# A decoder block on one core: the first input tile issued by ScalarE's queue, the second by SyncE's

## The chip, the cores and the metric

The kernel runs on one core of a Trainium2 chip. A core has TensorE (PE in the profile, its weight loads PEld), VectorE (DVE), ScalarE (ACT), GpSimd (POOL) and SyncE (SP), each with its own instruction stream; they meet through semaphores. SyncE and ScalarE issue DMAs, each into its own queue: in the profile q1 is the queue that SyncE feeds and q10 the one that ScalarE feeds. The metric is the device time of one execution in microseconds (us); lower is better.

## What is computed

One layer of a hybrid decoder on 256 tokens of width 1024: RMSNorm and one wide input projection, from which attention (8 heads of 64) and a causal depthwise convolution branch take their inputs, gates that merge the two, an output projection, a residual, then a squared-ReLU MLP of width 4096 with residual and a last RMSNorm. Cut to its core:

```python
h = rmsnorm(x, g_mix[l])                      # x: (1, 256, 1024) float32
proj = h @ w_in[l]                            # q, k, v, conv input u, two gates
o = moba_attention(q, k, v)                   # 256 tokens are one block: causal attention
cz = conformer_conv(u + b_glu, w_dw, ...)     # GLU, 31 taps, LayerNorm, swish
merged = sigmoid(ga) * (o @ w_attn_up[l]) + sigmoid(gc) * (cz @ w_conv_pw[l] + b_conv_pw[l])
x = x + merged @ w_out[l]
h = rmsnorm(x, g_ffn[l])
x = x + square(relu(h @ w_ff1[l])) @ w_ff2[l]
return rmsnorm(x, g_final)
```

The change concerns the first few microseconds: how x, the gain g_mix and the first weights come in.

## The kernel before

ScalarE makes the high parts (`w_hi`, `a_hi`), VectorE the low ones (`w_lo`, `a_lo`). Weights come in units of 512 rows by 512 columns (1 MB) into four slots of `raw`; the first four units come in smaller pieces, so that work can begin on a part.

Each engine has one program, written by hand, in which the order of the lines is the order of the instructions. What matters of each for the change:

SyncE (line 369 on) issues both tiles of x (lines 382 and 383), then the pieces of the first weights: two of 128 KB (line 385), then pieces of 128 and 256 KB (line 379), and later whole units (line 374). None of these first issues waits for anything.

ScalarE (line 458 on) issues the rows of g_mix (line 459) and of four small vectors (b_dw, ln_g, ln_b and g_ffn, line 462); the small rows lie in parts of the tile `o_t`. It then loads a function table and makes a first sigmoid (line 474), copies the transposed g_mix out of PSUM (line 481), and scales the transposed chunks of x by it into `a_hi` (line 486), with casts of weights in between (lines 489, 470, 494).

VectorE casts the first two weight pieces (line 798), then makes `a_lo` (line 803) and `w_lo`.

TensorE (line 1132 on) starts with `WARM` = 7 matmuls on a tile of zeros (line 1169), whose results are not used. Then it transposes, in this order, the rows of g_mix, the eight chunks of tile 0, the eight chunks of tile 1, and the rows of the small vectors (all with the helper at line 1134). Each waits for its own load:

```python
1171  pe.wait_ge(ident_made, 1)
1172  pe.wait_ge(gmix_full, 16)
1173  transpose(ps[:, SB0, 0:KD], gmix_rows).then_inc(gmix_tr, 1)
1174  for t in range(TT):
1175      pe.wait_ge(x_full[t], 16)
1176      for k in range(KD):
1177          last = transpose(x_chunk(k)[:, t * P:t * P + P], res[:, t, k * P:k * P + P])
...
1182  pe.wait_ge(vec_full, 16 * 4)
```

The first real matmuls (line 1189, low-part products line 1200) follow; from 18.4 us on come the units of the projection with lines 1140, 1141 and 1142, and so on to the end.

Of the kernel before, what the change touches and what calls it, by code (L numbers as in the profile page):

```python
# [8 lines left out]
TT = T // P  # L9
# [92 lines left out]
def build(nc, x, g_mix, w_in, b_glu, w_dw, b_dw, ln_g, ln_b, w_conv_pw, b_conv_pw,  # L102
# [5 lines left out]
    x_v = x.rearrange("b (t p) d -> p (b t) d", p=P)  # L108
# [8 lines left out]
    def unit_source(n):  # L117

        if n < U_ATTN:
            b, half = divmod(n, 2)  # L120
            rows = win_v[:, HK * half:HK * half + HK]
            return rows[:, :, ORDER[b] * W:ORDER[b] * W + W]
        if n < U_OUT:
            v = wattn_v if n < U_CONV else wconv_v
            col = (n - U_ATTN) % 2
            return v[:, :, col * W:col * W + W]
        if n < U_FF:
            half, col = divmod(n - U_OUT, 2)
            return wout_v[:, HK * half:HK * half + HK, col * W:col * W + W]
        return wff1_v[:, HK * (n - U_FF):HK * (n - U_FF) + HK, 0:W]  # L130

    def glu_source(n, part):

        b, half = divmod(n, 2)
        col = (ORDER[0] + part) * W + b * W // 2
        return win_v[:, HK * half:HK * half + HK, col:col + W // 2]

    with ExitStack() as ctx:
        def sb(name, shape, dt=F32):
            return ctx.enter_context(nc.sbuf_tensor(name, shape, dt))  # L140

        def sem(name):
            return ctx.enter_context(nc.semaphore(name))
# [11 lines left out]
        res = sb("res", [P, TT, D])  # L155
# [90 lines left out]
        x_full = [sem(f"x_full{t}") for t in range(TT)]  # L246
# [121 lines left out]
        @block.sync  # L368
        def _(sp):
            def load(n, source):  # L370

                if n >= SLOTS:
                    sp.wait_ge(lo_made, n - SLOTS + 1)
                sp.dma_start(raw[:, n % SLOTS], source).then_inc(raw_full[n % SLOTS], 16)

            def load_halves(n, rows, full):

                for part in range(2):
                    sp.dma_start(raw[:, n, rows, part * W // 2:(part + 1) * W // 2],
                                 glu_source(n, part)[:, rows]).then_inc(full, 16)  # L380

            for t in range(TT):
                sp.dma_start(res[:, t], x_v[:, t]).then_inc(x_full[t], 16)
            for part in range(2):
                sp.dma_start(raw[:, 0, 0, part * W // 2:(part + 1) * W // 2],
                             glu_source(0, part)[:, 0]).then_inc(first_parts[part], 16)
            load_halves(0, slice(1, 2), first_full)
            load_halves(0, slice(2, HK), raw_full[0])
            load_halves(1, slice(0, 2), second_full)
            load_halves(1, slice(2, HK), raw_full[1])  # L390
            load_halves(2, slice(0, 2), third_full)
            load_halves(2, slice(2, HK), raw_full[2])
            sp.dma_start(glu_bc, b_glu.to_broadcast([P, D])).then_inc(glu_full, 16)
            for rows in (slice(0, DW_ROWS), slice(DW_ROWS, TAPS * CC)):
                sp.dma_start(dw_rows[rows], w_dw.rearrange("l j (c p) -> (l j c) p", p=P)[rows]).then_inc(dw_full, 16)
            load_halves(3, slice(0, 2), fourth_full)
            load_halves(3, slice(2, HK), raw_full[3])
            for n in range(4, U_LOOP):
                load(n, unit_source(n))
                if n == 8:  # L400
                    sp.dma_start(bias_bc[:], b_conv_pw.to_broadcast([P, D])).then_inc(bias_full, 16)
                if n == U_LOOP - 1:

                    sp.wait_ge(bias_set, 2 * TT)
                    sp.dma_start(gfin_bc[:], g_final.rearrange("(a d) -> a d", a=1).to_broadcast([P, D])).then_inc(bc_full, 16)
            with sp.Fori(0, FB - 1) as i:
                for j in range(4):
                    if j < 2:
                        source = wff1_v[:, HK * j:HK * j + HK, bass.ds(i * W + W, W)]
                    else:  # L410
                        source = wff2_v[bass.ds(i, 1), :, :, (j - 2) * W:(j - 1) * W].rearrange("f p c n -> p (f c) n")

                    sp.wait_ge(lo_made, i * 4 + (U_LOOP + j - SLOTS + 1))
                    sp.dma_start(raw[:, j], source).then_inc(raw_full[j], 16)
            for j in range(2):
                load(U_LAST + j, wff2_v[FB - 1, :, :, j * W:j * W + W])
            for count, (t, low, high) in enumerate(SCALED):

                sp.wait_ge(out_made, count + 1)
                sp.dma_start(out_v[:, t, low:high], res[:, t, low:high]).then_inc(stored, 16)  # L420
            sp.wait_ge(stored, 16 * (TT + len(SCALED)))
# [34 lines left out]

        @block.scalar
        def _(act):
            act.dma_start(gmix_rows, g_mix.rearrange("l (c p) -> (l c) p", p=P)).then_inc(gmix_full, 16)
            for row, v in ((V_BDW, b_dw), (V_LNG, ln_g), (V_LNB, ln_b), (V_GFFN, g_ffn)):  # L460
                rows = v.shape[1] // P
# [1040 lines left out]
```

## Time and profile before

| what | us |
|---|---|
| median of 3 runs | 347.45 (347.12 to 347.56) |
| the profiled execution | 347.64 |
| its span, first to last instruction | 346.0 |
| TensorE busy in it | 339.8 |
| VectorE busy | 248.0 |
| ScalarE busy | 201.3 |

The profile is one execution. The page gives busy times and the chain of work that ended last; answers of the trace give, for a stretch, the instructions in order of time, the waits and who ended them, the DMA queues' packets, and for a line that issues DMAs the time from issue to landing. Times are counted from the span's start. A "q" behind an engine's name stands for its sequencer, which issues DMAs.

### The profile page before, as it was taken

Reading aid. Unit: us, or ns where it says so; the run is one execution under the profiler, and the core shown is the slowest. Engines: PE = TensorE matmul, PEld = TensorE weight load, DVE = VectorE, ACT = ScalarE, POOL = GpSimd, SP = SyncE. Lnnn points to the kernel's source line nnn. Section 1 sums busy time; section 2 is a strip of 40 time slices with the busy share of each in tenths; the row PEclk is TensorE's granted clock in tenths of the full one; section 3 lists DMA queues with packets and bytes.
Section 4 is the critical chain, followed back from the end, with each engine's and each line's share of the span. In section 5 each row is a group of like instructions: output and inputs, shape, how many; then the busy total and the mean of one; then the engine's idle time right before and its main releaser. Section 6 shows DMA issues by size and latency. Waiting matters only on the chain.

```text
span 346.0 us, 4628 instructions
## 1 busy us (share of the span) xinstructions
PE 339.8 (98%) x1732; PEld 286.9 (83%) x1732; DVE 248.0 (72%) x302; ACT 201.3 (58%) x257; POOL 10.7 (3%) x19
## 2 busy tenths in 40 slices
PE   8999999999999999999999999999999999999994
PEld 5888888888878888888888888888888888889883
DVE  2988999999999899946766648637476384663823
ACT  4958898789888476344864427334364253551443
POOL 1000010010000300000000000000000000000000
PEclk9999999999999999999999999999999999999999
DMA  8999579989573727792436671935719357260003
GB/s 275 358 381 390 186 196 245 242 213 296 147 245 129 276 80 242 229 318 94 151 121 244 225 253 31 336 126 183 263 47 331 145 159 246 80 242 0 0 0 121
DMA packets 35422, 67.90 MB, mean 196 GB/s; under 512 B 1465, under 2 KB 6097, under 8 KB 35409
## 3 DMA queue, kind: packets, MB, share of 16 engines
q1 hardware_dynamic: 34200, 64.08, 54.6%
q0 software_dynamic: 864, 3.15, 5.0%
q10 hardware_dynamic: 344, 0.49, 0.4%
q8 instruction: 9, 0.15, 0.2%
q14 instruction: 5, 0.03, 0.0%
HBM read 63.52 MB, written 1.05 MB: 187 GB/s over the span
## 4 chain that ended last, share of the span: by engine, by line
PE 98%; DVE 0%; issue 0%; DVEq 0%; ACT 0%
PE ps L1140 19%; PE ps L1141 19%; PE ps L1142 19%; PE ps L1420 17%; PE ps L1428 9%; PE ps L1298 4%; PE ps L1134 3%; PE ps L1305 2%; PE ps L1189 2%; PE ps L1200 1%; PE ps L1169 1%; PE ps L1244 1%; PE ps L1264 1%; PE ps L1381 1%; PE ps L1472 0%; PE ps L1471 0%
## 5 line engine op out<-in xcount | busy, mean ns | idle before, releaser
L1140 PE MATMUL ps<-w_hi,a_both 128*128 128x512 f32 x240 | 94.2, 392 | 0.0
L1141 PE MATMUL ps<-w_hi,a_both 128*128 128x512 f32 x240 | 93.5, 390 | 0.0
L1142 PE MATMUL ps<-w_lo,a_both 128*128 128x512 f32 x240 | 93.4, 389 | 0.0
L1075 DVE TENSOR_TENSOR w_lo<-raw,w_hi 128x2048 fp32r<-128x2048 f32 x28 | 63.5, 2287 | 6.2 <-ACT w_hi L733 6.2
L470 ACT CAST w_hi<-raw 128x2048 fp32r<-128x2048 f32 (+1 forms) x30 | 53.7, 1799 | 21.0 <-PE ps L1142 18.4
L784 DVE TENSOR_TENSOR w_lo<-raw,w_hi 128x2048 fp32r<-128x2048 f32 x26 | 59.2, 2281 | 3.5 <-ACT w_hi L470 3.5
L1420 PE MATMUL ps<-b_both,w_hi 128*128 128x512 f32 x256 | 61.3, 390 | 0.0
L733 ACT CAST w_hi<-raw 128x2048 fp32r<-128x2048 f32 x28 | 52.9, 1915 | 7.5 <-PE ps L1142 7.5
L1420 PEld LDWEIGHTS ps<-b_both,w_hi 128*128 128x128 f32 x256 | 47.4, 188 | 9.4
L1142 PEld LDWEIGHTS ps<-w_lo,a_both 128*128 128x128 f32 x240 | 45.0, 188 | 9.4
L1140 PEld LDWEIGHTS ps<-w_hi,a_both 128*128 128x128 f32 x240 | 45.1, 188 | 9.2 <-issue 0.2
L1141 PEld LDWEIGHTS ps<-w_hi,a_both 128*128 128x128 f32 x240 | 45.1, 188 | 8.9
L1054 DVE TENSOR_TENSOR nat<-ps,nat 128x512 f32<-128x512 f32 x16 | 11.1, 692 | 40.6 <-ACT nat L711 40.6
L711 ACT COPY nat<-ps 128x512 f32<-128x512 f32 x16 | 9.4, 587 | 52.9 <-PE ps L1428 52.8
L862 DVE SCALAR_TENSOR_TENSOR conv<-z,dw,conv 128x256 f32<-128x256 f32 x92 | 37.4, 473 | 0.0
L1428 PEld LDWEIGHTS ps<-b_both,w_lo 128*128 128x128 f32 x256 | 33.0, 191 | 1.3
L1428 PE MATMUL ps<-b_both,w_lo 128*128 128x256 f32 x256 | 33.4, 283 | 0.0
L717 ACT CAST a_both<-nat 128x1024 fp32r<-128x1024 f32 x7 | 7.3, 1049 | 21.8 <-PE ps L1142 21.6
L1067 DVE TENSOR_TENSOR a_both<-nat,a_both 128x1024 fp32r<-128x1024 f32 x7 | 8.6, 1224 | 14.1 <-ACT a_both L717 14.1
L1140 PE MATMUL ps<-w_hi,b_both 128*128 128x512 f32 x44 | 17.3, 393 | 0.0
L1142 PE MATMUL ps<-w_lo,b_both 128*128 128x512 f32 x44 | 17.1, 389 | 0.0
L1141 PE MATMUL ps<-w_hi,b_both 128*128 128x512 f32 x44 | 17.1, 389 | 0.0
(161 smaller groups left out, 318.8 us busy)
## 6 DMA issues: line engine op xcount, KB each, us to landing
raw<-in_w_ff_dram SPq DMA_DIRECT2D x32, 1024.0 KB, 5.5
raw<-in_w_in_dram SPq DMA_DIRECT2D x14, 1024.0 KB, 7.6
raw<-in_w_out_dram SPq DMA_DIRECT2D x4, 1024.0 KB, 5.1
raw<-in_w_in_dram SPq DMA_DIRECT2D x14, 256.0 KB, 6.2
silu_x<-gates POOLq DMA_DIRECT2D x4, 512.0 KB, 6.4
raw<-in_w_attn_up_dram SPq DMA_DIRECT2D x2, 1024.0 KB, 5.3
raw<-in_w_conv_pw_dram SPq DMA_DIRECT2D x2, 1024.0 KB, 4.9
res<-in_x_dram SPq DMA_DIRECT2D x2, 512.0 KB, 3.8
```

Of the source, the lines that this page charges most:

```text
L470: nc.scalar.copy(w_hi[:, n % SLOTS, part], raw[:, n % SLOTS, part]).then_inc(hi_made, 1)
L733: nc.scalar.copy(w_hi[:, slot], raw[:, slot]).then_inc(hi_made, 1)
L784: nc.vector.tensor_tensor(w_lo[:, n % SLOTS], raw[:, n % SLOTS], w_hi[:, n % SLOTS].bitcast(F32), ALU.subtract).then_inc(lo_made, 1)
L862: nc.vector.scalar_tensor_tensor(out=conv[:, c], in0=z[:, c, tap:tap + T], scalar=dw[:, w:w + 1], in1=conv[:, c], op0=ALU.mult, op1=ALU.ad ...
L1054: nc.vector.tensor_tensor(hid[:, pair], ps[:, TB + 2 * half:TB + 2 * half + 2, 0:T], hid[:, pair], ALU.add).then_inc(sum_made, 1)
L1075: nc.vector.tensor_tensor(w_lo[:, slot], raw[:, slot], w_hi[:, slot].bitcast(F32), ALU.subtract).then_inc(lo_made, 1)
L1140: nc.tensor.matmul(dst, lo[:, tok], w_hi[:, slot, k], start=start, stop=False, skip_group_check=seeded)
L1141: nc.tensor.matmul(dst, hi[:, tok], w_hi[:, slot, k], start=False, stop=False, skip_group_check=seeded)
L1142: return nc.tensor.matmul(dst, hi[:, tok], w_lo[:, slot, k], start=False, stop=stop, skip_group_check=seeded)
L1298: nc.tensor.matmul(ps[:, banks[c]], w_hi[:, n % SLOTS, k, cols], a_both[:, kk].rearrange("p a t -> p (a t)"), start=kk == 0, stop=False)
L1420: nc.tensor.matmul(ps[:, TB + c], w_hi[:, slot, k, cols], b_both[:, kk].rearrange("p a t -> p (a t)"), start=kk == 0, stop=False)
L1428: last = nc.tensor.matmul(ps[:, TB + c, 0:T], w_lo[:, slot, k, cols], b_hi[:, kk], start=False, stop=kk == KD - 1)
```

## The change

The load of tile 0 of x moves from SyncE's program to ScalarE's, where it becomes the first instruction, ahead of the loads of g_mix and of the small vectors. SyncE's program begins with tile 1 and goes on with the weights as before. The semaphores, the data and all other lines are the same.

```diff
--- before.py
+++ after.py
@@ -379,8 +379,7 @@
-            for t in range(TT):
-                sp.dma_start(res[:, t], x_v[:, t]).then_inc(x_full[t], 16)
+            sp.dma_start(res[:, 1], x_v[:, 1]).then_inc(x_full[1], 16)
             for part in range(2):
                 sp.dma_start(raw[:, 0, 0, part * W // 2:(part + 1) * W // 2],
                              glu_source(0, part)[:, 0]).then_inc(first_parts[part], 16)
@@ -456,6 +455,7 @@
         @block.scalar
         def _(act):
+            act.dma_start(res[:, 0], x_v[:, 0]).then_inc(x_full[0], 16)
             act.dma_start(gmix_rows, g_mix.rearrange("l (c p) -> (l c) p", p=P)).then_inc(gmix_full, 16)
```

On ScalarE, at the start of its program (o_t with 8 rows is g_mix, with 4 rows b_dw), before (-) and after (+):

```order
-L457 UNCONDITIONAL_BRANCH
+L456 UNCONDITIONAL_BRANCH
+L458 DMA res<-in_x_dram 128x1024
 L459 DMA o_t<-in_g_mix_dram 8x128
 L462 DMA o_t<-in_b_dw_dram 4x128
```

One load of 128 rows by 1024 now stands ahead of the load of g_mix; nothing else of ScalarE moved.

On SyncE, at the start of its program (res is x, raw the weights, gates holds the bias b_glu at first), before (-) and after (+):

```order
 L368 UNCONDITIONAL_BRANCH
-L383 DMA res<-in_x_dram 128x1024 x2
-L385 DMA raw<-in_w_in_dram 128x256 x2
+L382 DMA res<-in_x_dram 128x1024
+L384 DMA raw<-in_w_in_dram 128x256 x2
 L379 DMA raw<-in_w_in_dram 128x256 x2
 L379 DMA raw<-in_w_in_dram 128x2x256 x10
```

One of two x loads is gone ahead of the weights; the order of the rest is as before. The programs of TensorE and VectorE are the same, GpSimd's too.

## Rows read from the trace of the kernel before

**Rows 1.** The page: busy us (share) xinstructions of each engine; chain that ended last.

```profile
PE 339.8 (98%) x1732; PEld 286.9 (83%) x1732; DVE 248.0 (72%) x302; ACT 201.3 (58%) x257; POOL 10.7 (3%) x19
...
PE 98%; DVE 0%; issue 0%; DVEq 0%; ACT 0%
```

**Rows 2.** Waits of PE, whole span: engine line, waited for, us in total, times, longest.

```profile
PE ps L1169 <- DVE zero_b L787: 1.2, 1, 1.2
```

**Rows 3.** Chain that ended last, from the start: start us, us, what.

```profile
1.21 3.17 PE ps L1169 x7
4.37 3.30 PE ps L1134 x18
7.67 2.04 PE ps L1189 x8
...
13.37 1.81 PE ps L1189 x8
```

**Rows 4.** Timeline from 0 to 22 us: start us, us, engine, line, instruction, xcount.

```profile
0.76 0.86 SPq L383 DMA_DIRECT2D res<-in_x_dram  x2
0.76 0.60 ACTq L459 DMA_DIRECT2D o_t<-in_g_mix_dram  x1
...
1.40 0.27 ACTq L462 DMA_DIRECT2D o_t<-in_b_dw_dram  x1
...
1.70 0.31 ACTq L462 DMA_DIRECT2D o_t<-in_ln_g_dram  x1
...
2.73 1.28 ACT L474 ACT_TABLE_LOAD   x1 [2.73 <-issue]
...
4.30 0.18 PEld L1134 LDWEIGHTS ps<-ident,o_t 8*128 8x128 f32 x1 [0.84 <-issue]
...
4.50 2.77 PEld L1134 LDWEIGHTS ps<-ident,res 128*128 128x128 f32 x16
...
5.82 0.71 DVE L798 CAST w_hi<-raw 128x256 fp32r<-128x256 f32 x2 [4.67 <-DMA raw<-in_w_in_dram]
6.79 0.84 ACT L486 ACTIVATE a_both<-ps,gmix 128x256 fp32r<-128x256 f32 x2 [2.01 <-PE ps L1134]
...
7.44 0.23 PE L1134 MATMUL ps<-ident,o_t 20*128 20x20 f32 x1
...
7.61 2.11 PE L1189 MATMUL ps<-w_hi,a_both 128*128 128x512 f32 x8
```

**Rows 5.** DMA packets from 1.7 to 1.85 us: queue, packets, MB, share.

```profile
q10 hardware_dynamic: 16, 0.00, 11.3%
```

**Rows 6.** Line 383's first load (tile 0), issued at 0.76: issue to landing.

```profile
DMA to landing us min/median/max: 3.4/3.4/3.4
```

**Rows 7.** Line 383's second load (tile 1), issued at 1.20: count, issue, landing.

```profile
L383 SPq DMA_DIRECT2D res<-in_x_dram x1: 418/418/418, 1.2 to 1.2; - x1
...
DMA to landing us min/median/max: 4.3/4.3/4.3
```

**Rows 8.** Timeline of PEld from 4.80 to 6.66 us.

```profile
4.78 1.94 PEld L1134 LDWEIGHTS ps<-ident,res 128*128 128x128 f32 x9
```

**Rows 9.** Timeline of PEld from 6.70 to 7.30 us.

```profile
6.48 0.79 PEld L1134 LDWEIGHTS ps<-ident,res 128*128 128x128 f32 x6
```

**Rows 10.** Stretches: busy us (xcount) by engine, then granted clock, DMA share, GB/s.

```profile
4.20:6.68 2.48, 2.48 (x12) 2.35 (x12) 0.59 (x2) 0.19 (x2) 0.00 (x0) 1.00 1.03 352
6.68:7.30 0.62, 0.62 (x8) 0.59 (x6) 0.00 (x0) 0.51 (x2) 0.00 (x0) 1.00 1.06 373
```

**Rows 11.** Line 385's first load (weights), issued at 1.7: issue to landing.

```profile
DMA to landing us min/median/max: 4.1/4.1/4.1
```

**Rows 12.** DMA packets from 4.85 to 5.6 us.

```profile
q10 hardware_dynamic: 24, 0.01, 3.6%
```

**Rows 13.** DMA packets from 1.85 to 3.55 us (all queues that moved any).

```profile
q1 hardware_dynamic: 142, 0.54, 89.3%
```

**Rows 14.** DMA packets from 3.55 to 4.1 us.

```profile
q10 hardware_dynamic: 8, 0.00, 1.6%
```

**Rows 15.** DMA packets from 4.6 to 4.85 us.

```profile
q10 hardware_dynamic: 8, 0.00, 3.6%
```

## The prediction

> **What bounds the kernel now.** I read the page first: TensorE is busy for 339.8 of 346.0 us, and 98% of the chain that ended last is TensorE's own work [rows 1]. Then the waits of TensorE over the whole span: there is one, 1.2 us, and it ends with the memset that feeds the warm-up matmuls [rows 2]. So from 1.2 us on TensorE is never kept waiting in a way that the profile shows. Nothing that merely arrives earlier can shorten this run; what arrives too late lengthens it, and nothing behind takes it back, since no later wait of TensorE exists to absorb a delay. The end of the program (last squares, scaling, stores) follows TensorE's last matmul and moves with it.
>
> The chain of the first 20 us shows the order that matters [rows 3]: seven warm-up matmuls from 1.21, then eighteen transposes from 4.37 (one of the rows of g_mix, sixteen of x, one of the small vectors), then the first real matmuls at 7.67. The timeline shows who feeds them [rows 4]. The gain g_mix is issued at 0.76 on ScalarE's queue, is used by the very first transpose at 4.30, and stands ahead of all sixteen transposes of x in TensorE's program order. Its packets were over quickly: in the stretch from 1.7 to 1.85 us ScalarE's queue (q10) moved 16 small packets [rows 5], which are eight rows with eight completions. It then lay ready for over 2 us. Tile 0 of x landed 3.4 us after its issue at 0.8, so at 4.2 [rows 6], just before its first use at 4.50. Tile 1 landed 4.3 us after 1.2, so at 5.5 [rows 7]; its first transpose is the ninth of sixteen, at 4.50 + 8 x 0.213 = 6.2, which leaves 0.7 us of slack.
>
> One more thing is read from the transposes. Nine weight loads take 1.94 us, steps of 0.213 [rows 8]; six that straddle the end take 0.79 [rows 9], which is one step of 0.21, four of 0.109 and a last load of 0.14. So TensorE runs at 1.2 GHz up to about 6.6 us and at 2.4 GHz after. The granted clock's column reads 1.00 in both stretches [rows 10]; I go by the spacing. The rise came after 5.4 us (1.21 to 6.6) in which TensorE worked nearly without a break. The real matmuls then run at 1.81 / 8 = 0.226 us each, the warm-ups of the same 512 columns at 3.17 / 7 = 0.45 [rows 3]: a microsecond at the low level does half the work of one at the high.
>
> **The change part by part.** *Tile 1 and the weights are issued earlier on SyncE's queue.* SyncE has one x load instead of two, so all that follows goes out some 0.43 us sooner (half of 0.86 for two [rows 4]). Worth nothing: tile 1 had 0.7 us of slack, and the first weight parts, which landed at 1.7 + 4.1 = 5.8 [rows 11], are cast at 5.82 to 6.53 while the first matmul starts at 7.6 behind the scaling of x that ScalarE begins at 6.79 [rows 4].
>
> *ScalarE issues a load of 512 KB first.* The issue of such a load takes about 0.43 us (0.86 / 2), so g_mix is issued at about 1.2 instead of 0.76, and the four small vectors, the table load and the first sigmoid come 0.43 later. The table load would end at 2.73 + 1.28 + 0.43 = 4.4; the next work of ScalarE is the copy of the transposed g_mix, needed by nobody before 6.79 [rows 4]. The small vectors are needed by the transpose at 7.44; in the trace before their packets were over by 5.6 [rows 12], so 0.43 more is covered too.
>
> *g_mix now stands behind tile 0 in the same queue, while tile 1 uses the same DMA engines.* This is the term that counts. From 1.85 to 3.55 the engines were 89% busy with x alone and no packet of q10 ran [rows 13]. The second load of q10 (b_dw), issued at 1.40 with nothing of its own queue left ahead, moved its packets only between 3.55 and 4.1, behind tile 0; the third (ln_g), issued at 1.70, between 4.6 and 4.85, at the end of tile 1 [rows 4, 14, 15]. A small load thus waits for what was handed to the engines before it, whatever queue that came by. With x0 and x1 both handed over at 0.76 and g_mix at 1.2, g_mix is in ln_g's place: behind 1 MB. (Its own issue was the first of its queue and took 0.60 [rows 4]; if tile 0's takes as long in that place, g_mix goes out at 1.4, which changes nothing in this.) Bounds for its landing: below, by 4.30 as now (no loss); above, 5.5, when the second tile of the 1 MB landed [rows 7]. I take 5.2, nearest to ln_g's packets (until 4.85 [rows 15]) with some tenths for the write to be reported. TensorE then starts its first transpose at 5.2 instead of 4.30: 0.9 us idle (bounds 0 and 1.2). Since this falls into the low level, it is worth 0.9 x 0.5 = 0.45 us at the end, if the clock still rises at 6.6. Both tiles have landed by then, so the sixteen transposes follow without another wait.
>
> The Trainium skill, DMA: Bandwidth & Descriptors, section "Queues, rings and completion order", says that each DMA engine consumes one queue's ring in order and takes turns between queues packet by packet. By its first half g_mix cannot overtake tile 0, as argued; by its second half b_dw, alone in its queue, should have had a turn soon after 1.40, and the trace shows no packet of it before 3.55 [rows 13]. By turns alone the landing would still be that of the shared megabyte, and the sum the same.
>
> *The clock's rise.* The idle stretch falls into the middle of the 5.4 us of work after which the clock rose. Bounds for the rise: below, unchanged at 6.6, at no cost; above, as long after the restart as it took before, 5.2 + 5.4 = 10.6. I take 10.0, nearer the upper end: the warm-ups alone (3.0 us of unbroken work) had not brought the rise by 4.3, so most of the run-up must be made again, and the warm-ups may count for a little. From 6.6 to 10.0 are 3.4 us at half the rate: a loss of 1.7 us.
>
> Sum: 0.45 + 1.7 = 2.15 us. The profiled execution took 347.64 us (span 346.0 and 1.64 around it), the median of the runs 347.45. So 349.79 for an execution like the profiled one, and 349.6 beside the median.
>
> **The rivals.**
>
> *The rise stays.* g_mix is late, but the clock rises when it did (or, in executions where it rises before the idle stretch, the idle is paid at the full rate). Cost 0.45 to 0.9: 347.9 to 348.35. For it: the idle stretch is 0.9 us among 5.4, and the warm-ups ahead of it count. Against: no rise came of the warm-ups alone.
>
> *Not slower: g_mix is not late.* It lands by 4.30, that is within 3.1 us of its issue at 1.2. Then TensorE goes on as before and the time is 347.45. For it: b_dw's packets, issued at 1.40, were over by 4.1 [rows 14], 2.7 us later, and if tile 0 were handed over ahead of tile 1 as a whole, g_mix would stand right behind tile 0, which landed at 4.2 [rows 6]. Against: tile 1 is issued at the same moment as tile 0, and only a landing before 4.30 saves it.
>
> *The rise comes one such run-up later still* (TensorE waits again during the slow stretch): another 1.7, 351.3. Against: at the low level TensorE is the slower side, so ScalarE and VectorE keep ahead.
>
> *Faster.* The issue of both tiles at once lets x land sooner. The Trainium skill, DMA: Bandwidth & Descriptors, section "Issuing engines are not separate DMA queues", holds that a second issuing engine saves issue time only; here that is the 0.43 us above. No row shows TensorE waiting for x, so the price is 0 and only a luckier rise of the clock could show a gain: 347.0.
>
> **How the numbers follow.** Forecast (late and the rise put off) 0.55; late with the rise kept 0.25; not late 0.12; later still 0.04; faster 0.04. A difference of under 0.2%, 0.7 us, is what a measurement of this kernel cannot tell from no change. The forecast, the later case and the part of "rise kept" above 348.15 (0.07) are slower: 0.66. The rest of it and "not late" are the same: 0.30. Faster 0.04. Range: the upper end takes the upper bounds, idle 1.2 x 0.5 = 0.6 and a rise at 5.5 + 5.4 = 10.9 for 4.3 x 0.5 = 2.15, together 2.75: 350.2, and a tenth for the spread of the runs, 350.3. The lower end reaches to the not-late case, 347.5.
>
> **What would show it.** In the profile after: TensorE idle ahead of the transpose of g_mix at line 1134, from 4.2 to about 5.2, ended by the DMA of g_mix (right) or no idle time there (wrong). Packets of q10 with 4096 bytes and of q1 side by side from 1.7 to 4.8. Sixteen transposes of x back to back. The spacing of 0.213 for all of them, and of some 0.4 for the first real matmuls up to about 10 us (right), or a fall to 0.109 within the transposes at 6.6 (the rise stays). From there to the end all of TensorE's stretches as long as before, merely later. The prediction is wrong if g_mix lands before 4.3, or if TensorE's later work makes the loss up.

## The result: slower, by an idle stretch of TensorE at the start and a clock that rises later

| | median, us | lowest to highest |
|---|---|---|
| before | 347.46 | 347.02 to 347.83 (13 executions) |
| changed | 349.90 | 348.17 to 351.04 (13 executions) |

The ratio over all executions is 1.0061, 95% interval 1.0047 to 1.0074, or 1.6 to 2.6 us; the medians differ by 2.4 us. The forecast was 349.6. The profiled execution took 350.12 us, 2.48 more than the profiled one of before.

TensorE's waits over the whole span, one row before [rows 2] (engine, line, what it waited for, us in total, times, longest):

```profile
PE ps L1134 <- DMA o_t<-in_g_mix_dram: 1.6, 1, 1.6
PE ps L1169 <- DVE zero_b L787: 1.2, 1, 1.2
```

One row is new, and it names the rows of g_mix. The chain that ended last, from the start (start us, us, what), to be read against [rows 3]:

```profile
0.76 0.41 ACTq L458
...
1.21 4.62 DMA o_t<-in_g_mix_dram
5.83 0.14 issue
5.97 4.07 PE ps L1134 x18
10.04 2.18 PE ps L1189 x8
...
15.85 1.81 PE ps L1189 x8
```

The chain no longer begins with the warm-up matmuls but with ScalarE's issues of tile 0 and then of g_mix, which landed at 5.83, 4.62 us after its issue. The eighteen transposes start at 5.97 instead of 4.37 and take 4.07 instead of 3.30. The eight real matmuls that began at 13.37 before begin at 15.85: 2.48 later, all of the difference between the two executions. Behind that point nothing more is lost and nothing is won back. The largest group of matmuls of the page, for one, was busy for 94.2 us before, and now for 94.1:

```profile
L1140 PE MATMUL ps<-w_hi,a_both 128*128 128x512 f32 x240 | 94.1, 392 | 0.0
```

Why the transposes take longer is seen in TensorE's timeline from 5.5 to 10.1 us (start us, us, what):

```profile
5.97 0.24 PE L1134 MATMUL ps<-ident,o_t 8*128 8x8 f32 x1 [1.60 <-DMA o_t<-in_g_mix_dram]
6.14 3.67 PE L1134 MATMUL ps<-ident,res 128*128 128x128 f32 x16
9.75 0.29 PE L1134 MATMUL ps<-ident,o_t 20*128 20x20 f32 x1
9.97 0.64 PE L1189 MATMUL ps<-w_hi,a_both 128*128 128x512 f32 x1
```

Before, [rows 8, 9], the step between transposes fell from 0.213 to 0.109 at about 6.6 us. Now sixteen take 3.67 us, 0.22 for each step with the last one's own 0.4 taken off: all of them ran at 1.2 GHz. The first real matmul, at 9.97, still lasted 0.64, where the mean of such matmuls is 0.39; but the first eight together took 2.18 us in the chain, only 0.37 more than the 1.81 of full pace, so that no more than the first one or two can have run at half. The clock rose soon after 10, at 10.0 to 10.5, where it had risen at 6.6.

Why g_mix is late is seen in the DMA packets of three stretches, 1.75 to 2.5, 2.5 to 4.9 and 4.9 to 5.2 us (queue, packets, MB, share of the engines; q10 is ScalarE's):

```profile
q1 hardware_dynamic: 24, 0.10, 90.5%
...
q10 hardware_dynamic: 122, 0.50, 54.2%
q1 hardware_dynamic: 114, 0.42, 45.3%
...
q10 hardware_dynamic: 36, 0.02, 25.4%
```

Up to 2.5 us only tile 1 moved. Then the two tiles moved side by side, packet for packet, and g_mix's small packets ran at their end, between 4.9 and 5.2. Tile 1 landed 4.9 us after its issue at 0.76 and tile 0 5.1 us after the same moment:

```profile
L382 SPq DMA_DIRECT2D res<-in_x_dram x1: 387/387/387, 0.8 to 0.8; - x1
...
DMA to landing us min/median/max: 4.9/4.9/4.9
```

```profile
L458 ACTq DMA_DIRECT2D res<-in_x_dram x1: 415/415/415, 0.8 to 0.8; - x1
...
DMA to landing us min/median/max: 5.1/5.1/5.1
```

So tile 0, at 4.2 before [rows 6], came at 5.8, and tile 1, issued 0.44 earlier than before, came no earlier than before [rows 7].

The 13 executions of the changed kernel fall into three groups: three at 348.17 to 348.23, nine at 349.6 to 350.1, one at 351.04. Before, all lay within 0.8 us. Only the execution of 350.12 us has a profile.

### The profile page after: what moved, and what is told of

It reads as the page before. It is cut to its first block, busy times and chain, and to the rows that moved or that the text cites. A ratio compares the mean times of both kernels' runs of the same rounds, so it can differ in the third digit from the quotient of the medians.

```text
span 348.3 us, 4628 instructions
## 1 busy us (share of the span) xinstructions
PE 340.7 (98%) x1732; PEld 287.5 (83%) x1732; DVE 247.8 (71%) x302; ACT 201.0 (58%) x257; POOL 10.8 (3%) x19
## 4 chain that ended last, share of the span: by engine, by line
PE 97%; DMA 1%; DVE 0%; issue 0%; ACTq 0%; DVEq 0%; ACT 0%
PE ps L1140 19%; PE ps L1141 19%; PE ps L1142 19%; PE ps L1420 17%; PE ps L1428 9%; PE ps L1298 4%; PE ps L1134 3%; PE ps L1305 2%; PE ps L1189 2%; DMA o_t<-in_g_mix_dram 1%; PE ps L1200 1%; PE ps L1244 1%; PE ps L1264 1%; PE ps L1381 1%; PE ps L1472 0%; PE ps L1471 0%
## 5 line engine op out<-in xcount | busy, mean ns | idle before, releaser
L1140 PE MATMUL ps<-w_hi,a_both 128*128 128x512 f32 x240 | 94.1, 392 | 0.0
```

What stands on the lines that cost most here:

```text
L1140: nc.tensor.matmul(dst, lo[:, tok], w_hi[:, slot, k], start=start, stop=False, skip_group_check=seeded)
```

## Experiments: which wait, which queue, and what the clock has to do with it

The theory under test has two parts. First, the two tiles share the DMA engines, so that tile 0 lands late, and g_mix with it; the place of g_mix in the queue is the lesser matter. Second, TensorE's idle stretch costs twice: its own length at the low level of the clock, and a later rise of the clock. Rivals are that the queue place alone does it, that the use of a second queue does it, and that the clock has no part.

### g_mix ahead of tile 0 in ScalarE's queue

```diff
-            act.dma_start(res[:, 0], x_v[:, 0]).then_inc(x_full[0], 16)
             act.dma_start(gmix_rows, g_mix.rearrange("l (c p) -> (l c) p", p=P)).then_inc(gmix_full, 16)
+            act.dma_start(res[:, 0], x_v[:, 0]).then_inc(x_full[0], 16)
```

> The changed kernel, but ScalarE issues the rows of g_mix first and tile 0 of x second. Theory of sharing (both tiles move through the same DMA engines at once, so tile 0 lands late wherever g_mix stands): g_mix lands by 2.3 us and its transpose runs at 4.3, but tile 0 lands at 5.6 to 5.9, TensorE is idle for 1.1 to 1.4 us ahead of the first transpose of x, the clock rises at about 10 and the time is 349.5 to 349.9. Rival (all of the loss is g_mix's place behind 512 KB): no idle stretch, 347.5.

Measured: 349.94 us (349.69 to 350.16), ratio to before 1.0079 (1.0062 to 1.0096). TensorE's timeline from 4.2 to 9.2 us:

```profile
4.30 0.22 PE L1134 MATMUL ps<-ident,o_t 8*128 8x8 f32 x1
6.30 2.40 PE L1134 MATMUL ps<-ident,res 128*128 128x128 f32 x16 [1.77 <-DMA res<-in_x_dram]
```

g_mix is transposed at 4.30, as before the change, and nothing is gained by it: now the wait is for tile 0, which lands at 6.25, later than the 5.6 to 5.9 expected (it was issued 0.6 later, behind g_mix). So the loss does not hang on g_mix's place; that rival falls. Tile 0 was late in another way than the theory had it. The packets from 1.85 to 3.5 us:

```profile
q1 hardware_dynamic: 164, 0.51, 89.9%
q10 hardware_dynamic: 2, 0.00, 0.1%
```

Tile 0 was issued at 1.40, but up to 3.5 us none of its 512 KB moved. Here the two tiles did not share the engines from the start: tile 0 ran behind tile 1, which had been issued 0.64 us ahead of it.

This execution also shows the clock at work. The weight load of g_mix's transpose took 0.13 us, where it took 0.18 at the half level before [rows 4]:

```profile
4.30 0.13 PEld L1134 LDWEIGHTS ps<-ident,o_t 8*128 8x128 f32 x1 [0.84 <-issue]
```

Four stretches of it (us, busy of PE, PEld, DVE, ACT and POOL, then granted clock, DMA share, GB/s):

```profile
4.40:6.20 1.80, 0.13 (x1) 0.03 (x1) 0.29 (x1) 0.35 (x3) 0.00 (x0) 1.00 1.00 337
6.40:7.60 1.20, 1.20 (x12) 1.20 (x13) 0.29 (x1) 0.00 (x0) 0.00 (x0) 1.00 1.07 366
7.80:11.00 3.20, 3.20 (x11) 2.44 (x10) 2.81 (x7) 3.20 (x8) 0.00 (x0) 0.50 1.06 361
11.20:20.00 8.80, 8.80 (x41) 7.26 (x40) 7.16 (x10) 7.88 (x13) 0.71 (x1) 1.00 1.09 358
```

So the clock had already risen when TensorE went idle from 4.5 to 6.3. It was at the full level for the first transposes (twelve fall into 1.2 us), fell to half while TensorE was at work, and came back at 11. The time came out nearly as expected, but not by the single late rise, at about 10, that was expected. The stretch at 0.50 began more than a microsecond after the work had been taken up again; that the idle stretch brought it on is argued from the order of events. It is also not the common path: over the whole execution the granted clock was 0.992 in this one and 0.999 or 1.000 in the other three (a number that counts a fall, but not the half level ahead of the first rise: in [rows 10] it reads 1.00 there). Among the changed kernel's thirteen, one (349.96 us, 0.991) is as low.

### The changed kernel with its idle stretch filled

```diff
-WARM = 7
+WARM = 11
```

> The changed kernel with 11 instead of 7 warm-up matmuls: 4 x 0.427 = 1.7 us of work on zeros fill the idle stretch ahead of the transpose of g_mix. Theory (the idle stretch puts the clock's rise off, and that is the larger part of the loss): TensorE works from 1.2 us on without a break, the rise is back at 6 to 7 us, and only the late start at the low level remains, 1.7 x 0.5 = 0.85: 348.3. Rival (the loss is the late operands alone, the clock has no part in it): as the changed kernel, 349.9.

Measured: 348.23 us (348.14 to 348.79), ratio 1.0034 (1.0021 to 1.0046). The chain:

```profile
1.21 4.81 PE ps L1169 x11
6.01 2.21 PE ps L1134 x18
8.23 2.05 PE ps L1189 x8
```

No wait for a DMA is left; the transposes begin at 6.01, as late as in the changed kernel, but take 2.21 instead of 4.07, which is the full level of the clock. The loss shrinks from 2.4 us to about 1, and none of the six executions lies near 349.9. All that was added is work whose result nobody uses.

### The kernel before with the same fill

The same edit, made to the kernel before, as a control.

> The kernel before with 11 instead of 7 warm-up matmuls, every DMA as before: a control for the changed kernel with 11 warm-ups, which took 348.23. Theory (with the idle stretch filled, all that is left of the loss is the start of the transposes 1.65 us later at the low level, and the DMAs' new order has no other price): the same 348.2 here. Rival (the DMAs' new order costs something of its own later on): 347.5 to 347.9 here.

Measured: 348.14 us (347.55 to 348.66), ratio 1.0019 (1.0010 to 1.0029). The chain begins nearly as in the run above:

```profile
1.20 4.62 PE ps L1169 x11
5.83 2.21 PE ps L1134 x18
```

The intervals of the two ratios overlap, so the DMAs' new order shows no price of its own once the idle stretch is filled; a few tenths of a microsecond could not be told. What is left of the loss comes without any change to the DMAs, with the late start that both kernels share.

### The kernel before with tile 1 ahead of tile 0 in one queue

```diff
-            for t in range(TT):
+            for t in (1, 0):
                 sp.dma_start(res[:, t], x_v[:, t]).then_inc(x_full[t], 16)
```

> The kernel before with tile 1 issued ahead of tile 0, both still on SyncE's queue, g_mix alone at the head of ScalarE's. Theory (what counts is the bytes handed over ahead of or beside tile 0, not the queue): g_mix's transpose runs at 4.3, tile 0 lands at 5.4 to 5.8, TensorE is idle for about 1 us ahead of the first transpose of x, the rise is put off in most executions: 349.3 to 349.9. Rival (the loss comes with the use of two queues): no idle stretch, 347.5.

Measured: 349.44 us (347.82 to 350.31), ratio 1.0043 (1.0024 to 1.0062). TensorE's waits and then the landing of the second load (tile 0), issued at 1.20:

```profile
PE ps L1134 <- DMA res<-in_x_dram: 1.7, 1, 1.7
```

```profile
DMA to landing us min/median/max: 5.0/5.0/5.0
```

With one queue and g_mix in time, the median's loss is nearly that of the change: tile 0 lands at 6.2 behind tile 1, later than the 5.4 to 5.8 expected. Four of the six executions took 349.35 or more, two 347.8 to 347.9. It is the 512 KB ahead of tile 0, or beside it, that count, not the use of a second queue.

### Tile 1 held back until tile 0 has landed

```diff
+            sp.wait_ge(x_full[0], 16)
             sp.dma_start(res[:, 1], x_v[:, 1]).then_inc(x_full[1], 16)
```

> The changed kernel, but SyncE waits for tile 0 to land before it issues tile 1 and the weights, so that tile 0 and g_mix have the DMA engines to themselves. Read from the trace when g_mix's transpose starts. Theory of sharing: tile 0 lands at 4.1 to 4.3 and g_mix right behind, its transpose starts at 4.3 to 4.6; tile 1 then lands at about 7.0 and TensorE is idle there for some 0.7 us. Rival (a small load behind 512 KB in its own queue is late by itself): the transpose starts at 5.2 or later. The time is no test here: 348 to 350.

TensorE's timeline from 4.2 to 9 us (the edit moves its lines by one):

```profile
4.31 0.27 PE L1135 MATMUL ps<-ident,o_t 8*128 8x8 f32 x1
4.51 1.51 PE L1135 MATMUL ps<-ident,res 128*128 128x128 f32 x8
7.36 1.09 PE L1135 MATMUL ps<-ident,res 128*128 128x128 f32 x8 [1.34 <-DMA res<-in_x_dram]
```

With the engines to themselves, tile 0 and g_mix, in the same queue and the same order as in the changed kernel, are in time: the transposes begin at 4.31 as before the change. So tile 0 and g_mix are late because of what tile 1 and the weights move beside them, and not because they stand in ScalarE's queue. The price moves on to tile 1 and the weights: TensorE waits 1.34 us for tile 1 instead of the 0.7 expected, and the time is 350.4 (349.64 and 351.16, two executions). Holding back the rest is thus no cure.

One thing more stands in these lines. The first eight transposes take less than eight steps of 0.213, so the clock rose among them; after the idle stretch the other eight, in 1.09 us, still run at the full level, and the granted clock stays at 1.00 from 8.5 to 20. In this execution an idle stretch behind the rise was followed by no fall, unlike the one with g_mix first.

### An idle stretch without any change to the DMAs

```diff
-WARM = 7
+WARM = 3
```

> The kernel before with 3 instead of 7 warm-up matmuls: TensorE ends them at 2.5, transposes g_mix at 2.6 and waits for tile 0 until 4.15, 1.4 us idle, with every DMA as before. Theory (an idle stretch at this place puts the rise off whatever caused it): transposes of x start 0.35 earlier (worth 0.2), the rise comes 3.4 later (costs 1.7): 349.0. Rival (the changed DMAs, not the idle stretch, move the clock's rise): rise at 6.6, time 347.3.

Measured on the kernel before: 348.12 us (347.81 to 349.14), ratio 1.0026 (1.0014 to 1.0039). Less than the theory's 349.0, more than the rival's 347.3. The profiled execution took 349.12; its waits and chain:

```profile
PE ps L1134 <- DMA res<-in_x_dram: 0.9, 1, 0.9
PE ps L1134 <- DMA o_t<-in_g_mix_dram: 0.8, 1, 0.8
```

```profile
4.61 3.90 PE ps L1134 x17
8.51 2.74 PE ps L1189 x8
```

The seventeen transposes in 3.90 us are those of the low level, and in this execution the theory's total came out, though not its terms: tile 0 landed later than expected, so the transposes of x started at 4.61, 0.1 later than before the edit and not 0.35 earlier. Of seven executions two were at 349.1 and five at 347.8 to 348.4. So idle time at this place can put the rise off with no DMA moved, but it does not always do so. What decides it within one execution is open: only one execution of each kernel has a profile.

### One warm-up less

The runs point to one thing that might beat both kernels, six warm-ups on the kernel before, since tile 0 has landed by 4.2.

> The kernel before with 6 instead of 7 warm-up matmuls, the only way the runs point to for a gain on both kernels: the transposes could start 0.3 us earlier, since tile 0 has landed by 4.2. Theory: a warm-up is worth 0.427 x 0.5 = 0.2 us where it hides nothing, so 347.0 to 347.2, at the edge of what can be told. Rival (a short idle stretch, for a tile 0 that lands late in some executions, puts the rise off): single executions near 349, median 347.5 or more.

Measured: 347.21 us (347.00 to 347.98), ratio 0.9996 (0.9987 to 1.0005): no difference that can be told. No version beats the kernel before.

## Why the prediction came out as it did

**What bounds the kernel.** Right. A delay of 2.48 us ahead of the third group of matmuls is still 2.48 us at the end.

**Tile 1 and the weights issued earlier.** Worth nothing, as predicted, and less than that: tile 1's issue 0.44 earlier brought no earlier landing. The Trainium skill, DMA: Bandwidth & Descriptors, section "Issuing engines are not separate DMA queues", holds that a second issuing engine saves issue time only. The traces agree: with two queues both tiles were in at 5.8 here and at 5.7 with 11 warm-ups; with one queue, over five executions, at 5.5 to 6.2.

**g_mix behind tile 0.** Right in its mechanism, too small in its size; this is the step that missed. The term took 5.2 for g_mix's landing and 5.5 as the upper end, because the megabyte of x was in by 5.5 in the trace before. It was 5.83: beyond the bound. The bound took one execution's landing for the latest there could be. With one queue alone the second tile of the kernel before landed at 6.2 with 11 warm-ups, at 5.8 with 3 and at 5.5 with 6, and at 6.2 with tile 1 first. So the second queue is not shown to be slower than one, and why a given execution takes longer stays open. In the profiled one the start was slow: from 1.75 to 2.5 us 24 packets moved at a mean of 131 GB/s, and none of them was ScalarE's. And from its last small packets (by 5.2) to its landing g_mix took 0.6 us, not "some tenths". The first transpose slid by 5.97 - 4.30 = 1.67 us instead of 0.9, at half the rate 0.83 us instead of 0.45. The prediction also made the place behind tile 0 the point that counts. The experiments correct the weight: with g_mix in front the loss is the same, for tile 0 itself is late.

**Turns between queues.** The Trainium skill, DMA: Bandwidth & Descriptors, section "Queues, rings and completion order", has each DMA engine take turns between queues packet by packet. b_dw's late packets spoke against it before. The two tiles issued at the same moment agree with it: 122 packets against 114 from 2.5 to 4.9 us. In the run with g_mix first, tile 0, issued 0.64 later, does not: none of its 512 KB moved up to 3.5 us, while the other queue moved 164 packets from 1.85 on. There the measurement decides, and it goes with the prediction's own reading of [rows 13], that a load waits for what was handed to the engines before it.

**The clock's rise.** Taken at 10.0, with 6.6 and 10.6 as ends; it came between 10.0 and 10.5. At half the rate that is 1.7 to 1.95 us against 1.7. Both terms by their measured sizes give 2.5 to 2.8, where the two profiled executions differ by 2.48; the forecast's 2.15 was short by the idle term. Behind the rise itself stood one execution's numbers, and that it came so near to 10.0 has luck in it. The 6.6 is not fixed: with 6 warm-ups the sixteen transposes took 2.63 us instead of 3.00, so the rise fell earlier among them, and with 11 on the kernel before it came within the warm-ups (4.62 us for eleven, where the same eleven took 4.81 in the changed kernel). And the premise that the warm-ups alone bring no rise by 4.3 does not hold in the execution with g_mix first. That the idle stretch is what moves the rise was an argument then. The fill by four warm-ups shows it: the transposes start as late and the rise is early again. By the times with three warm-ups it does not do so in every execution.

**The rivals.** "Not late" needed g_mix by 4.30, and fell. "The rise stays" was priced at 347.9 to 348.35, and three of thirteen executions lie at 348.2; "later still" was priced at 351.3, and one lies at 351.04. So by their times these look not like different outcomes for the kernel but like different executions of it, with the forecast's case the most frequent. That the groups are cases of the clock is argued from their times alone; none of those four has a profile.

**Range and chances.** The median 349.9 lies in the range; one single execution, 351.04, lies beyond its upper end of 350.3, which was built from one late rise.

## What to carry to other kernels

Two loads of 512 KB issued at the same moment on two queues shared the DMA engines and both landed near the end of the megabyte, at 5.7 and 5.8. Issue first what is needed first, as the kernel before does, and expect no speed from a second queue when the first already fills the engines; holding the rest back until the first load has landed only moved the wait (350.4). Ahead of moving a load, list what stands in the consumer's program in front of its first use: here a 4 KB load gates 1 MB worth of transposes, and both were late together. An idle stretch of TensorE in its first microseconds may cost more than its own length: here 1.67 us cost 2.4 in the median, and filling it with work on zeros took 1.5 of that back.

## What was not expected of the hardware

- The queue that ScalarE feeds began to move tile 0's packets only after 2.5 us, though SyncE's load, issued at the same 0.76, had moved 24 packets by then. In the trace before, ScalarE's first load, 4 KB, had moved all its packets by 1.85 [rows 5]. It is not the queue as such: with 11 warm-ups and the same loads 7 packets of tile 0 had moved by 2.5, and with tile 1 held back 45.
- With g_mix first, the clock fell to half while TensorE was at work, more than a microsecond after an idle stretch had ended (granted clock 0.50 from 7.8 to 11.0, idle from 4.5 to 6.3). With tile 1 held back, an idle stretch of 1.34 us behind the rise was followed by no fall.
- One kernel's executions can lie in groups 1.7 us apart: nine near 349.9, three near 348.2. A single execution could have shown this change as a loss of 0.7 or of 3.6 us.
